# Two tiles multiplied from the raw residual behind norms 0, 2 and 3, rows of 2112 bytes, and another start for the FFN's region

## The chip, the core and the metric

The kernel runs on one core of a Trainium2 chip. TensorE (PE) multiplies, VectorE (DVE), ScalarE (ACT) and GpSimd (POOL) do the elementwise work, and SyncE (SP) issues the weight transfers. The metric is the device time in microseconds, the median of a few executions. Everything said of where time goes comes from one further execution that the hardware profiler recorded.

## What is computed

A decoder trunk of two layers over 512 tokens of width 1024, all in float32. Each layer has four sub-layers, and behind each of them a layer norm:

```python
def layer_norm(x, g, b):
    mu = mean(x); var = mean((x - mu) ** 2)
    return (x - mu) * rsqrt(var + EPS) * g + b

def swiglu(x, w_in, w_out):
    gate, up = split(x @ w_in, 2)
    return (silu(gate) * up) @ w_out

for l in range(2):
    x = layer_norm(ALPHA * x + 0.5 * swiglu(x, ffn1_in[l], ffn1_out[l]), ln1_g[l], ln1_b[l])   # norm 0
    x = layer_norm(ALPHA * x + hybrid_mixer(x, ...), ln2_g[l], ln2_b[l])                        # norm 1
    x = layer_norm(ALPHA * x + memory_cross_attn(x, mem, ...), ln3_g[l], ln3_b[l])              # norm 2
    x = layer_norm(ALPHA * x + 0.5 * swiglu(x, ffn2_in[l], ffn2_out[l]), ln4_g[l], ln4_b[l])   # norm 3
```

`hybrid_mixer` projects x to 17 tiles of 128 rows (named xa, ya, k, q, g, ca, cg) and to values, and runs a gated recurrence, a gated linear attention and a 31-tap convolution on them. The width of the FFN is 2816.

## The kernel before

**Layout.** Activations lie transposed: 128 features on the partitions, 512 tokens along the row. `x` is 8 tiles of 128x512 (KT = 8), the FFN's hidden layer 22 (FT = 22). A product in float32 is made of three passes in the type fp32r: every operand is a pair hi + lo, and a tile is hi·hi + hi·lo + lo·hi. `act_hi` and `act_lo` hold the pair of x, `h_hi` and `h_lo` that of the hidden layer, `w_hi` and `w_lo` that of the weights. A matmul takes 128x128 weights and a moving operand of 512 or, by halves of the tokens, 256 columns.

**Slots.** The weights come in 179 slots per layer, one slot per output tile (or half a tile of the FFN's second product). SP loads a slot into one of four buffers `raw`. ACT copies it to `w_hi` (L1120), POOL subtracts to `w_lo` (L468). There are two buffers of each, so ACT's copy for slot s waits until PE has finished slot s-2 (`slot_multiplied`), and both instructions stand in the queues of ACT and POOL in program order among that engine's other work. PE waits for `w_hi_made` at a tile's first matmul and for `slot_split` at its last third (`tile_of`, L547 to L553).

**The end of a stage.** DVE adds each output tile to the residual in `x` (`residual`, L1500), adds it to a sum (L1505) and its square, made by ACT (L1138), to a sum of squares (L1507). For norms 0, 2 and 3 the last tile, or the last two, are done by halves of the tokens, so that the norm of the first half can begin while PE multiplies the second. PE makes the means by a product with a constant (L686). ACT squares the mean (L1148) and takes the root (L1152); DVE makes variance and scale (L1516 to L1528), subtracts the mean and scales (L1552, L1558) two tiles at a time. ACT then applies gain and bias (L1158) and copies the pair of tiles to `act_hi` (L1173), and POOL subtracts to `act_lo` (L482).

**The start of the next stage.** `first_pair_by_halves` multiplies the first two slots (L608 hi·hi, L613 lo·hi, L618 hi·lo) with the half tiles of x in the order in which they arrive from that chain. The third slot on goes by `tile_of` with 512 columns. In the FFN, slots come in pairs, gate and up (`pair(i)`): ACT applies SiLU to the gate (L1199), DVE multiplies with the up tile (L1583) and splits into `h_hi` and `h_lo`. In the mixer the first slots are xa 0, xa 1, xa 2, cg 0, ca 0, k 0. ACT copies the xa tiles out of PSUM (L1288), DVE convolves them (L1640, L1645), waits for ca 0 (L1654) and goes through 24 taps of the long convolution (L1663, L1666).

**One region** holds the hidden layer (`h_hi`, `h_lo`) and, overlaid, everything of mixer and attention that isn't needed at the same time: `mem_hi`, `q_hi`, `q_lo`, `v_hi`, `pT_hi`, all of `tmp`. It is allocated last. By the sizes of the buffers ahead of it, and starts rounded to 32 bytes, it begins at byte 134368 of each partition, which is 32 bytes past a multiple of 64; every operand of a matmul in it begins there plus a multiple of 64. `act_hi`, `act_lo`, `w_hi` and `w_lo` begin at multiples of 64.

Of the kernel before, what the change touches and what calls it, by code (L numbers as in the profile page):

```python
# [22 lines left out]
F32 = mybir.dt.float32  # L23
# [6 lines left out]
LAYERS = 2  # L30
# [77 lines left out]

def x_count(layer, n, k, h=0):
    return KT + layer * XS + X_BASE[n] + h * KT + k + 1  # L110
# [24 lines left out]
MIX_STEPS = [("xa", 0, 0, None), ("xa", 1, 1, None), ("xa", 2, 0, ("xa", 0)),  # L135
# [27 lines left out]
EVAC = ([("xa", 0), ("xa", 1), ("xa", 2), ("cg", 0), ("k", 0), ("k", 1), ("q", 0), ("q", 1),  # L163
# [17 lines left out]
def hybrid_decoder(nc, x_in, mem_in, consts_in, vecs_in, mats_in, w_in1, w_out1, w_in2, w_out2,  # L181
                   w_mix, w_v, w_mixout, w_kv, w_q, w_o, out):
    ctx = ExitStack()
    with ctx:
# [5 lines left out]

        x = sb("x", [P, KT, SEQ])
        act_hi = sb("act_hi", [P, KT, SEQ], F32R)
        act_lo = sb("act_lo", [P, KT, SEQ], F32R)
# [5 lines left out]
        vecs = sb("vecs", [P, NV])  # L199
        mats = sb("mats", [P, 1024])  # L200
        small = sb("small", [P, 48])
        var = sb("var", [P, SEQ])
        block32 = sb("block32", [P, P])
        ends = sb("ends", [P, 2 * NCHUNK])
        norm_gain = sb("norm_gain", [P, DVT])
        lam = sb("lam", [P, 13 * AT])
# [22 lines left out]
        pT_lo = overlay("pT_lo", 14 * SEQ + SHIFT, [P, 2, SEQ])[:, :, :]  # L229
        region_end = ctx.enter_context(nc.sbuf_tensor("region", [P, 2 * FT * SEQ], F32))  # L230

        psum = ctx.enter_context(nc.psum_tensor("psum", [P, 8, SEQ], F32))

        ident = consts[:, C_ID:C_ID + P]
# [97 lines left out]

        evac = sem("evac")
# [129 lines left out]
        def _(pool):  # L463
# [15 lines left out]
            def split_x(layer, n, h, k):  # L479
                cols = HALVES[h]  # L480
                pool.wait_ge(x_hi_made, x_count(layer, n, k + 1, h))
                nc.gpsimd.tensor_tensor(act_lo[:, k:k + 2, cols], x[:, k:k + 2, cols],  # L482
                                        act_hi[:, k:k + 2, cols].bitcast(F32),
                                        ALU.subtract).then_inc(x_split, 2)

            def after_norm(layer, s, x_layer, n):

                split(layer, s)
                split_x(x_layer, n, 0, 0)
                split(layer, s + 1)  # L490
                for h in range(2):
                    for k in range(0 if h else 2, KT, 2):
                        split_x(x_layer, n, h, k)
# [5 lines left out]
            for layer in range(0, LAYERS):  # L499
# [5 lines left out]
                slots(layer, 2, S_MIX)  # L505
                after_norm(layer, S_MIX, layer, 0)
                slots(layer, S_MIX + 2, S_K + 2)
# [8 lines left out]
                slots(layer, S_IN[1] + 2, SLOTS)  # L516
# [3 lines left out]
        def _(pe):  # L520
# [84 lines left out]
            def first_pair_by_halves(layer, s, x_layer, n):  # L605

                def hi_by_hi(g, k, cols, start=False):
                    nc.tensor.matmul(psum[:, g, cols], weight(ring(layer, s + g), k)[0],  # L608
                                     act_hi[:, k, cols],
                                     start=start, stop=False)  # L610

                def lo_by_hi(g, k, cols):
                    nc.tensor.matmul(psum[:, g, cols], weight(ring(layer, s + g), k)[1],  # L613
                                     act_hi[:, k, cols],
                                     start=False, stop=False)

# [1392 lines left out]
```

## Time and profile before

| | us |
|---|---|
| median of three runs | 2272.5 (2272.23 to 2272.53) |
| the profiled execution, device time | 2275.68 |
| its span, first to last instruction | 2273.9 |
| PE busy | 2199.4 (97%) |
| granted TensorE clock, mean | 0.991 of full |

The page counts PE as busy in 97% of the span and ACT in 34%, DVE and POOL in under half. Some 75 us are left in which PE has nothing to multiply, and they lie at few places. A busy share says nothing of how fast the matmuls follow each other, so the spacing of their starts has to be read beside it. A row of the timeline stands for a run of equal instructions: start, time from the first start to the last end, and in brackets the idle time of the engine ahead of it and what ended it.

### The profile page before, as it was taken

The page shows a single profiled execution, that of the slowest core. Times are in us where ns is not written, and L with a number is a line of the kernel's source. Part 1 is how long each engine was busy: PE and PEld are TensorE (multiplying, and loading weights), DVE is VectorE, ACT ScalarE, POOL GpSimd, SP SyncE. Part 2 cuts the span into 40 slices and gives each one's busy share as a digit, 9 for nine tenths or more (in the row PEclk, how much of TensorE's full clock was granted, in tenths as well). Part 3 has the DMA queues.
Part 4 walks back from the last instruction along what each step waited for, and adds up shares of the span by engine and source line. Part 5 has one row for each costly group of instructions (what it writes and reads, how often), then busy time and mean ns, then how long its engine had stood idle before and what let it go on. Part 6 is the DMA issues. An engine that isn't in the chain of part 4 may idle for free. (4 is left out here: it accounts for less than half of the span.)

```text
span 2273.9 us, 26494 instructions
## 1 busy us (share of the span) xinstructions
PE 2199.4 (97%) x10932; PEld 1818.7 (80%) x10932; DVE 1044.4 (46%) x1108; ACT 783.4 (34%) x1066; POOL 998.8 (44%) x416
## 2 busy tenths in 40 slices
PE   7999999999999899999999999999999998999997
PEld 6888888788787788888878888887786887888886
DVE  2433234787735433332433332257877354333334
ACT  3322224735443422221333222246355334222223
POOL 5444444436432544444444444444265335444442
PEclk9999999999999999999999999999999999999999
DMA  4333322333322233332222333223243212333321
GB/s 165 100 95 96 111 99 56 86 101 103 111 84 65 66 100 95 96 114 92 72 91 93 102 96 114 87 65 84 84 118 105 83 65 70 98 94 101 111 90 50
DMA packets 96041, 210.89 MB, mean 93 GB/s; under 512 B 39344, under 2 KB 52016, under 8 KB 95664
## 3 DMA queue, kind: packets, MB, share of 16 engines
q1 hardware_dynamic: 93536, 205.55, 29.0%
q10 hardware_dynamic: 2384, 3.64, 0.5%
q8 instruction: 86, 1.41, 0.2%
q14 instruction: 35, 0.29, 0.0%
HBM read 207.06 MB, written 2.10 MB: 92 GB/s over the span
## 5 line engine op out<-in xcount | busy, mean ns | idle before, releaser
L468 POOL TENSOR_TENSOR w_lo<-raw,w_hi 128x1024 fp32r<-128x1024 f32 (+2 forms) x358 | 929.1, 2597 | 1228.2 <-ACT w_hi L1120 1228.0
L1120 ACT ACTIVATE w_hi<-raw 128x1024 fp32r<-128x1024 f32 (+2 forms) x358 | 401.5, 1122 | 1319.1 <-PE psum L553 1237.5
L547 PE MATMUL psum<-act_hi,w_hi 128*128 128x512 f32 x1840 | 726.1, 395 | 10.6 <-ACT w_hi L1120 4.1
L550 PE MATMUL psum<-act_lo,w_hi 128*128 128x512 f32 x1840 | 719.9, 391 | 0.0
L553 PE MATMUL psum<-act_hi,w_lo 128*128 128x512 f32 x1840 | 454.5, 389 | 0.0
L547 PEld LDWEIGHTS psum<-act_hi,w_hi 128*128 128x128 f32 x1840 | 347.6, 189 | 89.1 <-ACT w_hi L1120 4.7
L550 PEld LDWEIGHTS psum<-act_lo,w_hi 128*128 128x128 f32 x1840 | 347.8, 189 | 74.4 <-issue 2.4
L553 PEld LDWEIGHTS psum<-act_hi,w_lo 128*128 128x128 f32 x1840 | 345.3, 188 | 71.8
L1583 DVE TENSOR_TENSOR work<-work,psum 128x512 f32<-128x512 f32 x88 | 60.5, 688 | 611.4 <-PE psum L553 561.2
L547 PE MATMUL psum<-h_hi,w_hi 128*128 128x512 f32 x616 | 243.4, 395 | 0.0
L550 PE MATMUL psum<-h_lo,w_hi 128*128 128x512 f32 x616 | 243.1, 395 | 0.0
L1588 DVE TENSOR_TENSOR h_lo<-work,h_hi 128x512 fp32r<-128x512 f32 x88 | 237.5, 2698 | 6.5
L1500 DVE SCALAR_TENSOR_TENSOR x<-x,psum 128x512 f32<-128x512 f32 x56 | 38.5, 687 | 320.0 <-PE psum L553 319.9
L1507 DVE TENSOR_TENSOR work<-work 128x512 f32<-128x512 f32 x54 | 149.9, 2775 | 15.7 <-ACT work L1138 12.8
L553 PE MATMUL psum<-h_hi,w_lo 128*128 128x512 f32 x616 | 152.9, 395 | 0.0
L550 PEld LDWEIGHTS psum<-h_lo,w_hi 128*128 128x128 f32 x616 | 115.6, 188 | 28.2
L553 PEld LDWEIGHTS psum<-h_hi,w_lo 128*128 128x128 f32 x616 | 115.6, 188 | 28.2
L547 PEld LDWEIGHTS psum<-h_hi,w_hi 128*128 128x128 f32 x616 | 115.6, 188 | 27.9
L1666 DVE SCALAR_TENSOR_TENSOR psum<-tmp,vecs,psum 128x512 f32<-128x512 f32 x116 | 87.6, 755 | 9.2 <-issue 0.4
L1158 ACT ACTIVATE x<-x,vecs 128x256 f32<-128x256 f32 (+1 forms) x112 | 64.7, 620 | 21.2 <-DVE x L1558 16.1
L482 POOL TENSOR_TENSOR act_lo<-x,act_hi 128x512 fp32r<-128x512 f32 x40 | 51.4, 1292 | 19.3 <-ACT act_hi L1173 19.2
L1138 ACT ACTIVATE work<-x 128x512 f32<-128x512 f32 (+1 forms) x72 | 41.0, 571 | 44.1 <-DVE x L1510 37.8
(250 smaller groups left out, 2130.3 us busy)
## 6 DMA issues: line engine op xcount, KB each, us to landing
raw<-w_in SPq DMA_DIRECT2D x176, 512.0 KB, 3.5
raw<-w_out SPq DMA_DIRECT2D x64, 704.0 KB, 4.0
raw<-w_kv SPq DMA_DIRECT2D x32, 512.0 KB, 3.5
raw<-w_mix SPq DMA_DIRECT2D x26, 512.0 KB, 3.6
raw<-w_q SPq DMA_DIRECT2D x16, 512.0 KB, 3.6
raw<-w_o SPq DMA_DIRECT2D x16, 512.0 KB, 3.5
raw<-w_v SPq DMA_DIRECT2D x4, 768.0 KB, 4.1
raw<-w_mix SPq DMA_DIRECT2D x24, 128.0 KB, 3.2
```

The costliest lines, as they stand in the source:

```text
L468: nc.gpsimd.tensor_tensor(w_lo[:, n % SPLIT, 0:width], raw[:, n % RAW, 0:width], w_hi[:, n % SPLIT, 0:width].bitcast(F32), ALU.subtract).t ...
L482: nc.gpsimd.tensor_tensor(act_lo[:, k:k + 2, cols], x[:, k:k + 2, cols], act_hi[:, k:k + 2, cols].bitcast(F32), ALU.subtract).then_inc(x_s ...
L547: nc.tensor.matmul(o, hi, b_hi, start=start and k == 0, stop=False)
L550: nc.tensor.matmul(o, hi, b_lo, start=False, stop=False)
L553: last = nc.tensor.matmul(o, weight(r, k)[1], operand(k)[0], start=False, stop=stop and k == n - 1)
L1120: A(w_hi[:, n % SPLIT, 0:width], raw[:, n % RAW, 0:width], ACT.Copy).then_inc(w_hi_made, 1)
L1138: A(zsq(m)[:, cols], x[:, m, cols], ACT.Square).then_inc(z_squared, 1)
L1158: return A(x[:, k, cols], x[:, k, cols], ACT.Identity, bias=vec(c + 8), scale=vec(c))
L1507: V.tensor_tensor(zsqsum, zsqsum, zsq(m), ALU.add).then_inc(z_summed, 1)
L1583: V.tensor_tensor(h, work[:, i % 2, :], bank(2 * (i % 2) + 1), ALU.mult).then_inc(h_made, 1)
L1588: V.tensor_tensor(lo, h, hi.bitcast(F32), ALU.subtract).then_inc(h_split, 1)
L1666: V.scalar_tensor_tensor(total, u_pad[:, t, j:j + SEQ], w, total, ALU.mult, ALU.add)
```

## The change

It touches norms 0 and 2 of both layers and norm 3 of layer 0.

**Raw pair.** While the residual is being made, ACT also writes x·gain to a buffer z_hi (`raw_hi`) and DVE the rest x·gain − z_hi to z_lo (`raw_lo`), tile by tile, before any statistics are known. Behind each row of 512 tokens stand two more columns, gain and bias, which makes rows of 514 numbers; the row pitch is 528 numbers, 2112 bytes. `raw_pair` replaces `first_pair_by_halves`: it multiplies the first two slots with z, first half (256 columns) and second half (258), each half of each slot into a bank of its own. Since y = W·(x·gain)·scale − mean·scale·(W·gain) + W·bias, the two extra columns give what has to be subtracted and added, and `normed_sums` on DVE (and, for the gate, the bias of SiLU on ACT) turns the result into the tile that was wanted. ACT copies it out of PSUM first (`sums_of`).

**Second pair.** The third slot is multiplied by halves, as the normed x arrives (`second_pair`), and the fourth by `tile_of`. For norms 0 and 3 z lies in `act_hi` and `act_lo`, so the normed x goes to another place in the region first, is used there by slots three to five (in the FFN three to six), and is copied back by ACT (`returned`, eight copies of 128x1024) in between. For norm 2 z lies in the region and the normed x goes to `act_hi` as before.

**Order.** ACT's gain and bias of the first four tiles of the first half come before the square of the last tile, its copies after it; POOL's list is changed to match. In the mixer the convolution of xa 0 begins after both raw tiles have been normed. In the FFN the banks of the tiles move.

**Layout.** `act_hi` and `act_lo` get the pitch of 2112 bytes. The small buffers are allocated first, and one of 32 bytes stands ahead of the region, which now begins at byte 135424, a multiple of 64.

```diff
+ROW, PITCH = SEQ + 2, SEQ + 16
...
-        act_hi = sb("act_hi", [P, KT, SEQ], F32R)
+        acts_hi = sb("acts_hi", [P, KT, PITCH], F32R)
...
+        sb("to_64", [P, 8])
...
+            def raw_pair(layer, s, x_layer, n):
+                z_hi, z_lo = RAW_Z[n]
+                def half(j, h, between=None):
+                    r = ring(layer, s + j)
+                    cols = slice(HALF, ROW) if h else HALVES[0]
+                    o = psum[:, 2 * j + h, 0:HALF + 2 * h]
+                    for k in range(KT):
+                        pe.wait_ge(raw_hi_made, raw_part(x_layer, n, k, h))
+                        nc.tensor.matmul(o, weight(r, k)[0], z_hi[:, k, cols], ...)
+                        nc.tensor.matmul(o, weight(r, k)[1], z_hi[:, k, cols], ...)
+                        pe.wait_ge(raw_lo_made, raw_part(x_layer, n, k, h))
+                        last = nc.tensor.matmul(o, weight(r, k)[0], z_lo[:, k, cols], ...)
+                        if between and k == 5:
+                            between()
+                    return last
+                slot_ready(layer, s)
+                half(0, 0, lambda: stats_rest(x_layer, n, 1))
+                half(0, 1).then_inc(slot_multiplied, 1)
+                slot_ready(layer, s + 1)
+                half(1, 0)
+                half(1, 1).then_inc(slot_multiplied, 1)
+            def second_pair(layer, s, outs, x_layer, n):
...
+                hi_ready(layer, s)
+                pe.wait_ge(raw_sums_read, 2 * raw_norm(x_layer, n) + 1)
+                for h in range(2):
+                    hi_by_hi(h)
+                    if h == 0:
+                        hi_by_lo(0)
+                        slot_ready(layer, s)
+                    lo_by_hi(h)
+                hi_by_lo(1).then_inc(slot_multiplied, 1)
+                tile_of(layer, s + 1, outs[1], lambda k: (x_hi[:, k, :], x_lo[:, k, :]), KT)
...
+            def raw_hi(layer, n, m, cols):
...
+                A(z_hi[:, m, cols], x[:, m, cols], ACT.Identity,
+                  scale=vec(c + m)).then_inc(raw_hi_made, 1)
...
+                act.wait_ge(x_split, x_count(layer, 0, KT - 1, 1))
+                returned(0, range(0, 4))
+                A(xa_pad[:, 2, RG_K - 1:], read("xa", 2), ACT.Copy).then_inc(evac, 1)
+                returned(0, range(4, 6))
                 A(CC[0], read("cg", 0), ACT.Sigmoid).then_inc(evac, 1)
+                returned(0, range(6, 8)).then_inc(x_returned, 1)
...
                     V.tensor_tensor(zsqsum, zsqsum, zsq(m), ALU.add).then_inc(z_summed, 1)
+                    if later(layer, n):
+                        raw_lo(layer, n, m, 0, slice(0, SEQ))
...
+            def normed_sums(layer, n, j, to):
+                dve.wait_ge(raw_sums_read, 2 * raw_norm(layer, n) + j + 1)
...
+                V.scalar_tensor_tensor(t, psum[:, 6:8, HALVES[0]], minus_sums[:, j:j + 1], t,
+                                       ALU.mult, ALU.add)
+                dve.drain()
+                return V.tensor_tensor(t, t, psum[:, 4:6, HALVES[0]], ALU.mult)
```

PE at the start of the mixer of layer 0, behind norm 0, before. Its lines are L608 hi·hi, L613 lo·hi, L618 hi·lo, L686 the means:

```order
L753 MATMUL psum<-h_hi,w_lo 128x256 x11
L608 MATMUL psum<-act_hi,w_hi 128x256 [waits x_hi_made,w_hi_made]
L608 MATMUL psum<-act_hi,w_hi 128x256
L613 MATMUL psum<-act_hi,w_lo 128x256 [waits slot_split]
L613 MATMUL psum<-act_hi,w_lo 128x256
L608 MATMUL psum<-act_hi,w_hi 128x256 [waits x_hi_made]
...
L618 MATMUL psum<-act_lo,w_hi 128x256 [waits x_split]
```

The same place in the change, where L673, L675 and L678 are the three passes of the raw pair and L731 the means:

```order
L810 MATMUL psum<-h_hi,w_lo 128x256 x11
L673 MATMUL psum<-acts_hi,w_hi 128x256 [waits raw_hi_made,slot_split]
L675 MATMUL psum<-acts_hi,w_lo 128x256
L678 MATMUL psum<-acts_lo,w_hi 128x256 [waits raw_lo_made]
...
L731 MATMUL psum<-x,consts 128x256 [waits z_added]
L731 MATMUL psum<-work,consts 128x256 [waits z_squared]
L673 MATMUL psum<-acts_hi,w_hi 128x256 [waits raw_hi_made]
```

The first matmuls now wait for the raw operand, which depends on the residual alone, and the means stand behind 18 of them instead of behind 8.

ACT at the end of the same norm, the second half of the tokens, before (L1158 gain and bias, L1173 the copy to `act_hi`, L1144 the table of SiLU, L1288 xa 0 out of PSUM):

```order
L1158 ACTIVATE x<-x,vecs 128x256 x2
L1173 ACTIVATE act_hi<-x 128x2x256
L1158 ACTIVATE x<-x,vecs 128x256 x2
L1173 ACTIVATE act_hi<-x 128x2x256
L1144 ACT_TABLE_LOAD
L1144 ACTIVATE small<-small 128x1
L1120 ACTIVATE w_hi<-raw 128x1024
L1288 ACTIVATE tmp<-psum 128x512
```

And in the change (L1232 gain and bias, L1276 the copy, L1281 to L1283 `sums_of`, L1184 a slot's `w_hi`, L1321 a copy back):

```order
L1232 ACTIVATE x<-x,vecs 128x256 x2
L1276 ACTIVATE x_hi<-x 128x2x256
L1184 ACTIVATE w_hi<-raw 128x1024
L1232 ACTIVATE x<-x,vecs 128x256 x2
L1276 ACTIVATE x_hi<-x 128x2x256
L1281 ACTIVATE small<-psum 128x2
L1282 ACTIVATE tmp<-psum 128x256
L1283 ACTIVATE tmp<-psum 128x256
L1218 ACT_TABLE_LOAD
L1218 ACTIVATE small<-small 128x1
L1321 ACTIVATE acts_hi<-x_hi 128x2x512 x4
L1184 ACTIVATE w_hi<-raw 128x1024
```

Two copies of weights and two evacuations now stand among the steps of the norm, and four copies back ahead of the weights of the fifth slot.

DVE in the residual of norm 2, layer 0, at its first tiles, before:

```order
L1495 MEMSET work 128x1024
L1500 SCALAR_TENSOR_TENSOR x<-x,psum 128x512
L1505 TENSOR_TENSOR work<-work,x 128x512
L1507 TENSOR_TENSOR work<-work 128x512
L1500 SCALAR_TENSOR_TENSOR x<-x,psum 128x512
```

And in the change, where L1664 and L1667 are `raw_lo`:

```order
L1674 MEMSET work 128x1024
L1681 SCALAR_TENSOR_TENSOR x<-x,psum 128x512
L1686 TENSOR_TENSOR work<-work,x 128x512
L1688 TENSOR_TENSOR work<-work 128x512
L1664 TENSOR_TENSOR z_lo<-vecs,z_hi 128x8x2
L1667 SCALAR_TENSOR_TENSOR z_lo<-x,vecs,z_hi 128x512
L1681 SCALAR_TENSOR_TENSOR x<-x,psum 128x512
```

The raw part of a tile is made before the next tile is added to the residual.

## Rows read from the trace of the kernel before

**Rows 1.** Who PE waited for: us in total, times, longest.
```profile
PE psum L608 <- ACT act_hi L1173: 13.4, 20, 1.8
...
PE psum L618 <- POOL act_lo L482: 9.0, 5, 2.5
```

**Rows 2.** Stretch behind norm 0: PE, PEld, DVE, ACT, POOL busy, granted clock, DMA.
```profile
380.70:399.50 18.80, 15.26 (x103) 13.93 (x101) 11.11 (x19) 15.48 (x28) 11.98 (x10) 0.91 0.24 56
```

**Rows 3.** PE's timeline behind norm 0, layer 0: start, length, idle ahead.
```profile
380.73 0.41 PE L608 MATMUL psum<-act_hi,w_hi 128*128 128x256 f32 x2
...
410.54 0.39 PE L547 MATMUL psum<-act_hi,w_hi 128*128 128x512 f32 x1
```

**Rows 4.** The same behind norm 2, layer 0.
```profile
752.23 0.75 PE L1072 MATMUL psum<-q_hi,w_lo 128*128 128x256 f32 x5
754.80 0.47 PE L608 MATMUL psum<-act_hi,w_hi 128*128 128x256 f32 x2 [1.82 <-ACT act_hi L1173]
...
786.78 0.39 PE L547 MATMUL psum<-act_hi,w_hi 128*128 128x512 f32 x1
```

**Rows 5.** The same behind norm 3, layer 0.
```profile
1130.60 0.28 PE L608 MATMUL psum<-act_hi,w_hi 128*128 128x256 f32 x1
...
1152.33 0.79 PE L547 MATMUL psum<-act_hi,w_hi 128*128 128x512 f32 x1 [3.17 <-ACT w_hi L1120]
...
1175.69 0.39 PE L547 MATMUL psum<-act_hi,w_hi 128*128 128x512 f32 x1
```

**Rows 6.** PE's timeline, third passes of whole tiles: with act, h, q, mem.
```profile
62.30 1.98 PE L553 MATMUL psum<-act_hi,w_lo 128*128 128x512 f32 x8
67.74 1.98 PE L553 MATMUL psum<-act_hi,w_lo 128*128 128x512 f32 x8
...
344.36 2.73 PE L553 MATMUL psum<-h_hi,w_lo 128*128 128x512 f32 x11
352.06 2.73 PE L553 MATMUL psum<-h_hi,w_lo 128*128 128x512 f32 x11
...
730.40 2.02 PE L553 MATMUL psum<-q_hi,w_lo 128*128 128x512 f32 x8
...
742.66 1.12 PE L1072 MATMUL psum<-q_hi,w_lo 128*128 128x256 f32 x8
```

**Rows 7.** ACT's timeline behind norm 0, second half of the tokens.
```profile
392.15 1.08 ACT L1158 ACTIVATE x<-x,vecs 128x256 f32<-128x256 f32 x2
393.30 0.63 ACT L1173 ACTIVATE act_hi<-x 128x512 fp32r<-128x512 f32 x1
...
395.63 1.28 ACT L1144 ACT_TABLE_LOAD   x1
```

**Rows 8.** Groups by line and form: count, busy, mean ns.
```profile
L547 PE MATMUL psum<-h_hi,w_hi 128*128 128x512 f32 x616 | 243.4, 395 | 0.0
...
L1120 ACT ACTIVATE w_hi<-raw 128x1024 fp32r<-128x1024 f32 x290 | 307.1, 1059 | 947.9 <-PE psum L553 866.3 <-PE psum L571 34.2 <-issue 15.8
...
L468 POOL TENSOR_TENSOR w_lo<-raw,w_hi 128x1024 fp32r<-128x1024 f32 x290 | 705.8, 2436 | 954.8 <-ACT w_hi L1120 954.5
```

**Rows 9.** DVE and POOL at the first tiles of norm 2's residual, layer 0.
```profile
715.79 2.68 DVE L1507 TENSOR_TENSOR work<-work 128x512 f32<-128x512 f32 x1
718.39 0.67 DVE L1500 SCALAR_TENSOR_TENSOR x<-x,psum 128x512 f32<-128x512 f32 x1
...
715.32 5.41 POOL L468 TENSOR_TENSOR w_lo<-raw,w_hi 128x1024 fp32r<-128x1024 f32 x2 [20.49 <-ACT w_hi L1120]
```

**Rows 10.** DVE in the mixer of layer 0: ca 0, and the end of the taps.
```profile
416.19 0.69 DVE L1654 TENSOR_TENSOR tmp<-tmp,psum 128x512 f32<-128x512 f32 x1 [5.95 <-PE psum L553]
...
440.03 0.70 DVE L1687 SCALAR_TENSOR_TENSOR psum<-psum,tmp 128x512 f32<-128x512 f32 x1 [3.16 <-ACT tmp L1312]
```

**Rows 11.** Windows of 3.3 us before and in the drop of the clock behind norm 0.
```profile
387.60:390.90 3.30, 3.30 (x18) 3.30 (x17) 3.06 (x6) 2.06 (x4) 1.66 (x3) 0.50 0.63 110
384.00:387.40 3.40, 0.88 (x8) 0.77 (x7) 3.33 (x5) 2.67 (x6) 3.40 (x3) 1.00 0.15 32
```

More of the change, by code:

```diff
@@ L106, in group, with later, raw_part, raw_norm @@
     return layer * GROUPS + G_BASE[n] + h + 1
+ROW, PITCH = SEQ + 2, SEQ + 16
+RAW_NORMS = (0, 2, 3)
+PART_BASE, PARTS = {0: 0, 2: 9, 3: 19}, 28
+def later(layer, n):
+    return n in RAW_NORMS and (layer, n) != (LAYERS - 1, 3)
+def raw_part(layer, n, k, h=0):
+    part = k if k < WHOLE[n] or h == 0 else KT + k - WHOLE[n]
+    return layer * PARTS + PART_BASE[n] + part + 1
+def raw_norm(layer, n):
+    return layer * len(RAW_NORMS) + RAW_NORMS.index(n)
+def norm_of(layer, f):
+    if f:
+        return layer, 2
+    return (layer - 1, 3) if layer else None
+def hidden_bank(layer, f, i, g):
+    return 2 * ((i + (1 if norm_of(layer, f) else 0)) % 2) + g
+def out_bank(layer, f, m, h=0):
+    if norm_of(layer, f):
+        return 1 if h else 2 + m % 2
+    return 3 if h else m % 2
 def x_count(layer, n, k, h=0):
@@ L515, in _ @@
                 after_norm(layer, S_IN[1], layer, 2)
-                slots(layer, S_IN[1] + 2, SLOTS)
+                slots(layer, S_IN[1] + 4, SLOTS)
         @block.tensor
@@ L1194, in ffn @@
                 s0 = layer * SLOTS + S_IN[f]
+                raw = norm_of(layer, f)
                 for i in range(FT):
+                    if raw and i == 0:
+                        act.wait_ge(raw_normed, raw_norm(*raw) + 1)
+                        A(work[:, 0, :], work[:, 0, :], ACT.Silu,
+                          bias=sums[:, 1:2]).then_inc(gate_silu, 1)
+                        continue
                     w_hi_of(s0 + 2 * i + SPLIT)
@@ L1198, in ffn @@
                         act.wait_ge(h_made, base + i - 1)
-                    A(work[:, i % 2, :], bank(2 * (i % 2)), ACT.Silu).then_inc(gate_silu, 1)
+                    if raw and not f and i == 1:
+                        act.wait_ge(x_split, x_count(*raw, KT - 1, 1))
+                        returned(3, range(0, 4))
+                    A(work[:, i % 2, :], bank(hidden_bank(layer, f, i, 0)),
+                      ACT.Silu).then_inc(gate_silu, 1)
                     w_hi_of(s0 + 2 * i + 1 + SPLIT)
+                    if raw and not f and i == 1:
+                        returned(3, range(4, 8)).then_inc(x_returned, 1)
                     if f == 0 and i in (4, 5):
@@ L1565, in norm_by_halves @@
                         added_b()
+                    if later(layer, n):
+                        for m in range(WHOLE[n], KT):
+                            raw_lo(layer, n, m, h, HALVES[h])
                     dve.wait_ge(mean_squared, group(layer, n, h))
@@ L1582, in ffn @@
                     dve.wait_ge(gate_silu, base + i + 1)
-                    V.tensor_tensor(h, work[:, i % 2, :], bank(2 * (i % 2) + 1),
-                                    ALU.mult).then_inc(h_made, 1)
+                    if raw and i == 0:
+                        V.scalar_tensor_tensor(h, work[:, 3, :], sums[:, 3:4], work[:, 0, :],
+                                               ALU.add, ALU.mult).then_inc(h_made, 1)
+                    else:
+                        V.tensor_tensor(h, work[:, i % 2, :], bank(hidden_bank(layer, f, i, 1)),
+                                        ALU.mult).then_inc(h_made, 1)
                     dve.drain()
```

326 lines of the change are left out of this document (209 added, 117 removed), and 2 rows, old and new, of the table MIX_STEPS.

## Prediction

> **What bounds the kernel now.** I read the page's busy shares first: PE 97%, everything else far below. So the time is PE's, and two questions are left: where PE stands idle, and how densely its matmuls follow each other. The list of waits answers the first: of what PE waited for, the halves of x that arrive out of a norm are the largest kind, 13.4 us for act_hi and 9.0 us for act_lo [rows 1]. The windows show the place: behind norm 0 PE is busy for 15.26 of 18.80 us, and ACT for 15.48 [rows 2]. There PE follows the chain of the norm on ACT and DVE. The timeline gives each place's price. I measure from the last weight of the stage to the first matmul of the fifth slot, since the change rebuilds the first four: behind norm 0, 380.73 to 410.54, 29.8 us [rows 3]; behind norm 2, 752.82 (five halves of 0.12 from 752.23) to 786.78, 34.0 us [rows 4]; behind norm 3, where ACT also issues the vector loads of layer 1 and keeps the third slot waiting for 3.17 us, 1130.60 to 1175.69 for six slots, 45.1 us [rows 5]. Layer 1 repeats the first two within 0.2 us.
>
> The third view is the spacing. With act as the moving operand, 24 matmuls of 512 columns take 67.74 − 62.30 = 5.44 us, 226.7 ns each; with h, 33 take 352.06 − 344.36 = 7.70 us, 233.3 ns each; with q, (2.02 − 0.39)/7 = 233 ns [rows 6]. Nothing waits in any of the three. 256 columns take (1.12 − 0.28)/7 = 120 ns even with q [rows 6]. So whole tiles whose operand lies in the region are 6.6 ns per matmul slower.
>
> **Part 1, PE behind the norms.** The work itself, if nothing waits: 96 halves at 120 ns, 11.5 us, and the means among them, which I put at 0.9, 12.4 us, as before; then one slot by halves, 48 × 0.12 = 5.8 us, in place of 24 × 0.2267 = 5.4, and one whole slot, 5.4. That is 23.6 us against the 29.8 measured. Two columns more at 2.4 GHz are 0.8 ns, on 240 matmuls 0.2 us, left out.
>
> Now norm 0, step by step, with the durations of [rows 7, 8]: gain and bias of two tiles 1.08, copy 0.63, w_hi 1.06, w_lo 2.4, table 1.3; evacuating a raw tile I put at 1.0 (three short ACT reads). The raw operand of tiles 0 to 6 is ready long before, that of tile 7's second half two short instructions after its residual, at some 383.0, and PE wants it at 386. So PE runs from 380.73 through the raw pair without a wait, to 393.1. That is where the change gains: L608's and L618's waits in this stretch go. What is late next is ACT. Its list (two weight copies and two evacuations among eight pairs of tiles) puts w_hi of the third slot at 393.1, that of the fourth at 397.6, and the copy of the last pair of the second half at 399.3. PE waits 0.5 us for w_lo of the third slot at 395.6 and then, at 397.5, some 1.9 us for that last pair. It ends the third slot at 401.5 and the fourth at 406.95. 26.2 us, a saving of **3.6** in layer 0 and 3.8 in layer 1.
>
> Norm 2: the same list from 752.82, with three more waits. w_lo of the first slot is ready only at 753.55 (it was hidden behind L608's first waits); the means wait for the second halves of tiles 6 and 7, which DVE can't add before some 756.7 behind its norm of the first half, and ACT squares and scales them one by one, 1.5 us; ACT hands over w_hi of the third slot 0.9 us late. 30.4 us, a saving of 3.6. Against that stands a loss ahead of the norm. `raw_lo` of tile 0 stands in DVE's queue before the residual of tile 1 and has two operands in SBUF. L1507, which has two also, took 2.68 us while POOL ran, against 0.68 elsewhere [rows 9]; `raw_lo` meets POOL's second subtraction, which lasts to 720.7 [rows 9]. So the residual of tile 1 moves from 718.4 to some 721.7, and PE, which is at tile 3 by 721.2 and needs it, waits 1.2 us. Net **2.4** per layer. The Trainium skill ("SBUF — State Buffer", Who interferes with whom) says so too: a VectorE instruction with two SBUF inputs contends with a GpSimd one that reads SBUF, and the later one fully blocks. By that rule the wait is sure; were it free, this term would be 3.6.
>
> Norm 3: as norm 0 up to 1156.8. ACT's table, vector loads (some 4 us, which are behind the wait of 3.17 now) and SiLU put w_hi of the fifth slot 0.9 us late, and four copies back of 1.06 put that of the sixth 0.4 late. Six slots end at 1168.9 instead of 1175.7: **6.7**, most of it the 3.17 us wait and what stands behind it.
>
> Sum 3.6 + 3.8 + 2.4 + 2.4 + 6.7 = **18.9 us**.
>
> **Part 2, what the rest of the mixer makes of it.** Eight copies back (8.5 us) and two weight slots bring ACT to 414.7 before k 0 may start; PE wants k 0 at 415.6, so they are covered by 0.9 us, and beyond that they cost one for one. DVE norms both raw tiles first, which ends at 403.8, and has its three convolutions (3.3 each) done at 413.9; it used to have 5.95 us idle ahead of ca 0 at 416.19 [rows 10]. The long taps begin at 416.9 as before, and their end had 3.16 us idle behind it, waiting for ACT [rows 10]. So DVE can follow PE by those 3.2 us. I take nothing off.
>
> **Part 3, the region.** 22 tiles in two FFNs of two layers: three passes of 616 [rows 8], 1848 matmuls with h, and 6 whole tiles × 24 × 2 = 288 with q. If the 6.6 ns come from the start 32 bytes past a multiple of 64, they go: 2136 × 6.6 ns = **14.1 us**, all on PE's path, as PE doesn't wait in those stages. For it speaks that h and q, in the region, are slow and act, outside and on such a multiple, isn't [rows 6]. Below, the bound is nothing. Above, mem and v would add some 1.5, left out. The Trainium skill ("SBUF — State Buffer", Specifications) gives a line of 16 bytes; byte 134368 is already at one, so by it the term would be zero. No row shows it.
>
> **Part 4, the clock.** Behind norm 0 PE was busy 0.88 of 3.40 us, and then had half the clock for 3.3 us [rows 11]: 1.2 in place of 2.4 GHz. In it 18 halves fit, where 3.30/0.12 = 27 would at the full clock: 1.1 us lost. Whole tiles, all column time, can lose up to half of such a stretch, 1.7. I count 1.6 for a drop that PE's own work fills. The waits left over (1.9, and 1.5 and 2.0 behind norm 2) are shorter than the 2.52 that went before it, but not by much. In the before the drops lay beside waits and cost little. I take 1.5 drops, **+2.5 us**; bounds 0 and 8.
>
> **The sum.** 2275.7 − 18.9 − 14.1 + 2.5 = 2245.2 on the profiled execution, which is 3.2 above the median of the runs: 2242.
>
> **Rivals.**
> 1. The region's new start changes nothing: the 6.6 ns belong to the distance of the region from the weights or to something else in it. The rows can't tell start from place, since nothing in the region begins at a multiple of 64 and no operand outside it begins off one. For the start speaks that the excess is one fixed amount per matmul, with h as with q. Time: 2242 + 14 = 2256.
> 2. The saving is given back in the mixer or in new waits: the copies back or DVE's later convolutions reach PE (each microsecond of ACT past 0.9 costs one, in two layers), drops of the clock in all five places. Up to 10 of the 18.9 go: 2252.
> 3. The new pitch slows the other operand. Before, every row of act begins at the same remainder of any power of two up to 2048; at 2112 they step by 64. If what counts is a boundary of 128 bytes or the place of moving against stationary operand, each second row of act may be slow. By the code 5520 whole matmuls have act as moving operand (4 × 42 slots of the FFNs and 2 × 31 of mixer and attention, 24 each); half of them × 6.6 ns is 18 us, and 2260. If the step itself costs 6.6 ns on every one, 36 us: **2278, slower**. The point from which the whole change loses is 5.5 ns per matmul with act. Against it: all starts stay multiples of 64.
> 4. The raw pair doesn't run ahead, because its operand is late (raw_lo behind POOL on DVE, at each tile): then the 18.9 shrink to the 3 or 4 of norm 3, and 2257 is left.
>
> **How the numbers follow.** Forecast 0.53; rival 1 0.18; rival 2 0.12; rival 3 at 2260 0.05 and at 2278 0.06; rival 4 0.06. Its own range is 2236 to 2250 (no drop of the clock, PE's waits 0.5 shorter at five places; all bounds upward). The range for 8 in 10 reaches to rival 1 and beyond: 2233 to 2261. A measurement of this kernel tells 0.2% (4.5 us) from no change. Faster by that 0.88, within it 0.05, slower 0.07.
>
> **What would show it.** In the changed profile: the raw pair's lines without waits behind norms 0 and 3, and 12.4 us from its first matmul to the third slot's; a wait of some 2 us at the third slot for ACT's copy; one of 1.2 at the fourth tile of norm 2's residual; 24 matmuls with act in 5.44 us still, and 33 with h in 7.48 instead of 7.70. If h stays at 7.70, part 3 is wrong; if act's tiles take 5.6, rival 3 is right. If PE waits at k 0, or DVE's first decay (L1687 before) comes less than 3 us earlier, the mixer takes the saving back.

## The result

| | before | changed |
|---|---|---|
| median of four runs | 2272.5 us (2272.23 to 2273.72) | 2259.05 us (2258.05 to 2260.27) |
| span of the profiled execution | 2273.9 | 2256.2 |
| granted TensorE clock, mean | 0.991 | 0.997 |

The ratio is 0.994, 95% interval 0.9923 to 0.9957. The change gains 13.5 us, not the forecast's 30.5. The time lies inside the range, at the upper end, near rival 3's first case. The norms gave a little more than forecast, the region two thirds of its term, and the new pitch of the act operands took some 19 us back.

**Where PE stood idle.** The stretch behind norm 0 in the changed kernel, to be read against [rows 2]: length, busy time of PE, PEld, DVE, ACT, POOL, granted clock, DMA.

```profile
383.00:402.00 19.00, 17.25 (x140) 16.74 (x140) 11.40 (x24) 16.93 (x34) 14.51 (x10) 1.00 0.33 82
```

PE is busy for 17.25 of 19.00 us, before for 15.26 of 18.80, and the clock is not lowered. PE's timeline there, against [rows 3] (start, length, idle ahead and what ended it):

```profile
382.71 0.40 PE L810 MATMUL psum<-h_hi,w_lo 128*128 128x256 f32 x2
382.94 0.28 PE L673 MATMUL psum<-acts_hi,w_hi 128*128 128x256 f32 x1
...
395.24 1.10 PE L699 MATMUL psum<-x_hi,w_hi 128*128 128x256 f32 x8
...
400.94 0.50 PE L699 MATMUL psum<-x_hi,w_hi 128*128 128x256 f32 x2 [1.58 <-ACT x_hi L1276]
...
403.17 0.40 PE L605 MATMUL psum<-x_hi,w_hi 128*128 128x512 f32 x1
...
408.68 0.39 PE L605 MATMUL psum<-x_hi,w_hi 128*128 128x512 f32 x1
```

The raw pair takes 395.24 − 382.94 = 12.3 us without a wait, and the fifth slot begins 25.7 us after the last weight where it was 29.8. What is left is the wait for ACT's last copy. The list of waits (total, times, longest), whose first kinds of before [rows 1] are gone, shows it in all five places, with those that the forecast named:

```profile
PE psum L699 <- ACT x_hi L1276: 4.9, 3, 1.7
...
PE psum L605 <- ACT w_hi L1184: 3.9, 4, 1.0
PE psum L699 <- ACT acts_hi L1276: 3.2, 2, 1.6
```

**How densely the matmuls follow.** The third passes of whole tiles, against [rows 6]:

```profile
58.25 2.00 PE L611 MATMUL psum<-acts_hi,w_lo 128*128 128x512 f32 x8
63.78 2.00 PE L611 MATMUL psum<-acts_hi,w_lo 128*128 128x512 f32 x8
...
339.63 2.68 PE L611 MATMUL psum<-h_hi,w_lo 128*128 128x512 f32 x11
347.19 2.68 PE L611 MATMUL psum<-h_hi,w_lo 128*128 128x512 f32 x11
```

Two starts of the same pass are one tile apart: 24 matmuls with act take 5.53 us instead of 5.44; 33 with h take 7.56 instead of 7.70. Averaged over all such tiles that no wait and no drop of the clock interrupts, it is 230.3 ns each instead of 226.7, and 228.9 instead of 233.3. Nothing waits in either. The counts come from the groups:

```profile
L605 PE MATMUL psum<-acts_hi,w_hi 128*128 128x512 f32 x1744 | 691.8, 397 | 6.8 <-ACT tmp L1552 3.0
L605 PE MATMUL psum<-h_hi,w_hi 128*128 128x512 f32 x616 | 241.3, 392 | 0.0
```

So 3 × 1744 matmuls × 3.6 ns = 18.8 us lost with act, and 2136 (h and q) × 4.4 ns = 9.4 us gained.

### The profile page after: what moved, and what is told of

It is laid out like the page before. It is cut to its first block and busy times, and to the rows that moved or that the text cites. A ratio compares the mean times of both kernels' runs of the same rounds, so it can differ in the third digit from the quotient of the medians.

```text
span 2256.2 us, 26951 instructions
## 1 busy us (share of the span) xinstructions
PE 2191.8 (97%) x11052; PEld 1811.8 (80%) x11052; DVE 1088.1 (48%) x1194; ACT 834.4 (37%) x1168; POOL 1003.7 (44%) x416
## 5 line engine op out<-in xcount | busy, mean ns | idle before, releaser
L1184 ACT ACTIVATE w_hi<-raw 128x1024 fp32r<-128x1024 f32 (+2 forms) x358 | 401.6, 1122 | 1249.9 <-PE psum L611 1174.1
L605 PE MATMUL psum<-acts_hi,w_hi 128*128 128x512 f32 x1744 | 691.8, 397 | 6.8 <-ACT tmp L1552 3.0
L608 PE MATMUL psum<-acts_lo,w_hi 128*128 128x512 f32 x1744 | 684.7, 393 | 0.0
L611 PE MATMUL psum<-acts_hi,w_lo 128*128 128x512 f32 x1744 | 436.7, 392 | 0.0
L605 PEld LDWEIGHTS psum<-acts_hi,w_hi 128*128 128x128 f32 x1744 | 328.2, 188 | 87.2 <-issue 3.9
L608 PEld LDWEIGHTS psum<-acts_lo,w_hi 128*128 128x128 f32 x1744 | 328.1, 188 | 75.7 <-issue 2.4
L611 PEld LDWEIGHTS psum<-acts_hi,w_lo 128*128 128x128 f32 x1744 | 327.4, 188 | 72.8
L608 PE MATMUL psum<-h_lo,w_hi 128*128 128x512 f32 x616 | 241.1, 391 | 0.0
L1681 DVE SCALAR_TENSOR_TENSOR x<-x,psum 128x512 f32<-128x512 f32 x56 | 38.4, 686 | 292.8 <-PE psum L611 292.3
L1688 DVE TENSOR_TENSOR work<-work 128x512 f32<-128x512 f32 x54 | 146.9, 2721 | 14.8 <-ACT work L1212 12.3
L608 PEld LDWEIGHTS psum<-h_lo,w_hi 128*128 128x128 f32 x616 | 115.7, 188 | 25.2
L1232 ACT ACTIVATE x<-x,vecs 128x256 f32<-128x256 f32 (+1 forms) x112 | 64.5, 624 | 18.9 <-DVE x L1741 13.8
L1686 DVE TENSOR_TENSOR work<-work,x 128x512 f32<-128x512 f32 x54 | 48.6, 900 | 5.3 <-issue 0.4
```

The lines of the kernel that those rows point to most:

```text
L605: nc.tensor.matmul(o, hi, b_hi, start=start and k == 0, stop=False)
L608: nc.tensor.matmul(o, hi, b_lo, start=False, stop=False)
L611: last = nc.tensor.matmul(o, weight(r, k)[1], operand(k)[0], start=False, stop=stop and k == n - 1)
L1184: A(w_hi[:, n % SPLIT, 0:width], raw[:, n % RAW, 0:width], ACT.Copy).then_inc(w_hi_made, 1)
L1232: return A(x[:, k, cols], x[:, k, cols], ACT.Identity, bias=vec(c + 8), scale=vec(c))
L1686: V.tensor_tensor(zsum, zsum, x[:, m, :], ALU.add)
```

## Experiments on the layout: which address counts

**Undo and do one part alone.** Three kernels move one thing in the kernel before; a fourth gives it the new pitch and nothing else. `b_region_128` and `b_region_64`:

```diff
         lam = sb("lam", [P, 13 * AT])
+        sb("to_line", [P, 8])      # b_region_64: [P, 24]
```

> The kernel before with 32 unused bytes ahead of the FFN's middle region, so that the region (h, q, v) starts 0 bytes past a 128-byte line (before: 96 past, 32 past a 64-byte line); w_hi, w_lo and the act operands stay where they are, 0 past a 128-byte line; nothing else changes. Forecast's Part 3: the h and q matmuls of 512 columns go from 233.3 ns start to start to 226.8, 2136 of them, so 14 us less: 2258.5. Rival (only 4.5 ns are to be had, as in the changed kernel): 228.9 ns, 9.7 us less, 2263. Rival (a 64-byte line brings nothing by itself, the gain of the changed kernel came from elsewhere): 2272.5.

> The same with 96 unused bytes, so that the region starts 64 bytes past a 128-byte line. If a 64-byte line is what counts (forecast), the h and q matmuls run as in the kernel with 32 bytes, near 227 ns and 2258.5. If it is the place against 128 bytes, they run slower than there, some 229 to 231 ns, 2263 to 2267.

Measured: 2272.87 us (ratio 1.0001, 0.9992 to 1.001) and 2271.93 (0.9992, 0.9982 to 1.0001). h keeps its 7.70 us a tile in both:

```profile
344.82 2.73 PE L554 MATMUL psum<-h_hi,w_lo 128*128 128x512 f32 x11
352.52 2.73 PE L554 MATMUL psum<-h_hi,w_lo 128*128 128x512 f32 x11
```

A start at a 64-byte line, or at a 128-byte line, brings nothing by itself. So the cause that part 3 of the prediction assumed falls.

`b_front_64` moves x, act and the weights together:

```diff
+        sb("front", [P, 16])
         x = sb("x", [P, KT, SEQ])
...
         lam = sb("lam", [P, 13 * AT])
+        sb("to_same", [P, 16])
```

> The kernel before with 64 unused bytes ahead of x, so that x, the act operands, w_hi and w_lo all start 64 bytes past a 128-byte line instead of on it; the region stays 96 past one. If the place of w or act against 128 bytes counts (in the changed kernel both stand 64 past), the act matmuls go from 226.8 to 229 to 230.5 ns, 1760 of them, 4 to 7 us for each 2.2 to 3.7 ns times 1760, so 2276 to 2279. If only the 64-byte line or only the pitch counts: 226.8 ns and 2272.5.

Measured: 2275.13 us (1.0013, 1.0004 to 1.0023); act 226.7 ns as before, h 234.3. The place of act or w by itself doesn't count either: act keeps its speed, and the 2.3 us are about what 1 ns more on 2136 matmuls with h and q gives.

`b_pitch_2112`:

```diff
-        act_hi = sb("act_hi", [P, KT, SEQ], F32R)
+        act_hi = sb("act_hi", [P, KT, SEQ + 16], F32R)[:, :, 0:SEQ]
```

and the same for `act_lo`.

> The kernel before with the rows of the two act operands 2112 bytes apart instead of 2048, so that they start in turn 0 and 64 bytes past a 128-byte line; w_hi, w_lo and the region stay 0 and 96 past one. If the pitch is what slowed the act matmuls of the changed kernel (226.8 to 230.4 ns, 5280 matmuls of 512 columns in 24s): 230.4 ns here too, 19 us more, 2291.5. If every second row is slow only: half of that, 2282. If it was the place of w: 226.8 ns and 2272.5.

Measured: 2292.16 us (1.0087, 1.0071 to 1.0104), 19.4 us more. A tile with act takes 5.53 us, as in the changed kernel:

```profile
58.24 2.00 PE L553 MATMUL psum<-act_hi,w_lo 128*128 128x512 f32 x8
63.77 2.00 PE L553 MATMUL psum<-act_hi,w_lo 128*128 128x512 f32 x8
```

5520 × 3.6 ns is 19.9. The pitch alone accounts for the whole loss.

**Theory D: the distance between the moving and the stationary rows.** The stationary operand is the 128x128 block of weights that a matmul holds, the moving one the rows that stream past it. The buffers' places follow from their sizes. Before, act_hi starts at byte 32896 and w_hi at 90240: their distance, 57344, is a multiple of 256. h_hi starts at 134368, 44128 bytes behind w_hi, 96 past a multiple of 256. Of the four kernels above only `b_pitch_2112` changed act's distance, and none brought h's to zero: it was 128, 192 and 160 in the first three. In the changed kernel it is 64. `b_rel_0` brings it to 0 by 160 bytes ahead of the region; `b_w_64` takes act's to 192 by 64 bytes between act and w:

```diff
+        sb("to_256", [P, 40])      # b_rel_0: ahead of the region
...
+        sb("front", [P, 16])       # b_w_64: ahead of w_hi, and 64 bytes ahead of the region
```

> The kernel before with 64 unused bytes between the act operands and the weights' buffers: the act operands keep their addresses and their pitch of 2048, w_hi and w_lo move by 64 bytes (the region by 128, so that its distance from w goes from 96 to 160 past a multiple of 256). Theory D, formed from the first four runs: what counts is the distance between the moving rows and the stationary rows, modulo 256 bytes: 0 gives 226.9 ns, 64 gives 228.9, 96 to 192 give 233.3 to 234.3. Act's distance goes from 0 to 192 here: 233.3 ns instead of 226.9, 5280 matmuls, 34 us more, 2306 to 2309. Rival (each row's own address counts, act's is unchanged): 226.9 ns, 2273.

> The kernel before with 160 unused bytes ahead of the region, so that the distance from w_hi to h_hi and to q_hi is a multiple of 256 bytes (before: 96 past one); nothing else moves. The region starts 0 past a 128-byte line, as it did with 32 unused bytes, which brought nothing. Theory D: h and q matmuls go from 233.3 to 226.9 ns, 2136 of them, 13.7 us less, 2259. Rival (only the region's own address against a line of 128 counts, or nothing here): 233.3 ns, 2272.5.

Measured: `b_w_64` 2309.24 us (1.0159, 1.0144 to 1.0174), `b_rel_0` 2256.7 (0.993, 0.9915 to 0.9945). The first pair of rows is act in `b_w_64`, 5.60 us a tile or 233.3 ns, although act itself hasn't moved; the second is h in `b_rel_0`, 7.48 us or 226.7 ns:

```profile
59.08 2.03 PE L555 MATMUL psum<-act_hi,w_lo 128*128 128x512 f32 x8
64.68 2.03 PE L555 MATMUL psum<-act_hi,w_lo 128*128 128x512 f32 x8
```
```profile
341.82 2.66 PE L554 MATMUL psum<-h_hi,w_lo 128*128 128x512 f32 x11
349.30 2.66 PE L554 MATMUL psum<-h_hi,w_lo 128*128 128x512 f32 x11
```

Theory D holds on both sides: `b_rel_0`'s region stands on a 128-byte line as `b_region_128`'s did, and only the second is at the right distance from the weights.

**The same in the changed kernel.** `a_pitch_2304` takes a pitch of 2304 bytes, a multiple of 256; `a_both` also brings the region to a multiple of 256 from the weights; `a_region_96` drops the change's own 32 bytes.

```diff
-ROW, PITCH = SEQ + 2, SEQ + 16
+ROW, PITCH = SEQ + 2, SEQ + 64
...
-        sb("to_64", [P, 8])
+        sb("to_256", [P, 56])      # a_both alone; a_region_96: nothing here, pitch as changed
```

> The changed kernel with operand rows of 2304 bytes instead of 2112; the weights move by 3072 bytes, the region stays 64 past a multiple of 256 from them. Theory D: every act row is then a multiple of 256 bytes from the weights, 226.9 ns instead of 230.3, 5200 to 5280 matmuls, 18 us less than the changed kernel: 2241. h stays at 228.9. Rival (any pitch other than 2048 is slow): 230 ns and 2259.

> The changed kernel with rows of 2304 bytes and 192 more unused bytes ahead of the region, so that h and q are a multiple of 256 bytes from the weights too. Theory D: act 226.9 ns and h, q 226.9 instead of 228.9: 18 + 4.4 us less than the changed kernel, 2236.5. Rival (h was at its best already at a 64-byte line): 2241.

> The changed kernel without its 32 unused bytes ahead of the region: the part of the change on the 64-byte line undone, and nothing else. The region then starts 32 bytes past a 64-byte line, and its distance from the weights goes from 64 to 32 past a multiple of 256 bytes. By the forecast's Part 3 h and q go back to 233.3 ns: 2136 times 4.4 ns is 9.4 us more than the changed kernel, 2268.5. By theory D what counts is the distance: no run so far has had 32, it lies between 0 (226.8 ns) and 64 (228.9 ns), so 226.8 to 228.9, the same or up to 4.5 us less, 2254.5 to 2259.

Measured: `a_pitch_2304` 2238.68 us (0.985, 0.9835 to 0.9865), `a_both` 2234.9 (0.9831, 0.9814 to 0.9847), `a_region_96` 2267.5 (0.9974, 0.9964 to 0.9984). The first two came out as theory D had them, act at 226.7 ns in both, h at 228.9 and 226.7. The rows are act in `a_pitch_2304`, 5.44 us a tile, and h in `a_region_96`, 7.70:

```profile
58.03 1.98 PE L611 MATMUL psum<-acts_hi,w_lo 128*128 128x512 f32 x8
63.47 1.98 PE L611 MATMUL psum<-acts_hi,w_lo 128*128 128x512 f32 x8
```
```profile
340.83 2.73 PE L611 MATMUL psum<-h_hi,w_lo 128*128 128x512 f32 x11
348.53 2.73 PE L611 MATMUL psum<-h_hi,w_lo 128*128 128x512 f32 x11
```

The third kernel didn't: at a distance of 32, h takes 233.3 ns, the full excess, so theory D's guess that 32 lies between 0 and 64 was wrong, and the 2268.5 that part 3's rule gave for this kernel was close, for another reason than its own. The 32 bytes are worth some 8 us in the changed kernel because they bring the distance to 64.

All runs together, ns from one matmul of 512 columns to the next with the weights stationary, means over the undisturbed whole tiles:

| distance past a multiple of 256 bytes | ns | seen in |
|---|---|---|
| 0 | 226.7 | act before; h in `b_rel_0`, `a_both` |
| 32 | 233.3 | h in `a_region_96` |
| 64 | 228.9 | h in the changed kernel |
| 96 | 233.3 | h before |
| 128 | 233.3 | h in `b_region_128` (q 232.5) |
| 160 | 234.3 | h in `b_front_64`, `b_w_64` |
| 192 | 233.3 | h in `b_region_64`; act in `b_w_64` |

With a pitch of 2112 the rows of act stand at 0, 64, 128 and 192 in turn; the mean of the table's four values is 230.6, and 230.3 is what they take. What in the hardware makes it so (PE reads both operands out of SBUF, and the next weights are loaded while a tile streams) was not tried, and stays open. All rows of the weights lie a multiple of 256 bytes from each other, so the runs can't tell whether the weights in use or those being loaded next are the ones that count.

## Experiments on the norms and the clock

`a_both` against `b_rel_0` is the change without the two address effects, since whole tiles with act and h run at 226.7 ns in both: 2256.7 − 2234.9 = 21.8 us. By how much `a_both` leads in PE's timeline, and what each place gave:

| place | lead, us | the place alone | forecast |
|---|---|---|---|
| end of the first FFN | −0.4 | | |
| behind norm 0, layer 0 | 3.8 | 4.2 | 3.6 |
| third tile of the attention's output | 5.8 | 2.0, of it 1.8 the clock | 0 |
| its last whole tile | 4.4 | −1.4 | −1.2 |
| behind norm 2, layer 0 | 8.95 | 4.55 | 3.6 |
| behind norm 3 | 16.35 | 7.4 | 6.7 |
| behind norm 0, layer 1 | 20.75 | 4.4 | 3.8 |
| third tile of the attention's output | 19.2 | −1.6, the clock | 0 |
| its last whole tile | 17.9 | −1.3 | −1.2 |
| behind norm 2, layer 1 | 21.2 | 3.3 | 3.6 |

Two rows hold a drop of the clock that the place doesn't name: the base had one behind norm 2 in layer 0 and one behind norm 3, and they are priced below. The mixer takes nothing: the lead behind norm 0 is 3.8 us still at the end of the values' projection.

**The clock.** The kernel before had the granted clock at half (1.2 GHz) in eight stretches (leaving out the very end), 30.7 us in all: three of them behind the waits of norms 0 and 3, one of these of 6.8 us, two behind norm 2, three in the mixer and the attention. The changed kernel had it in one of 3.4 us, in the attention of layer 1. `b_fill` asks what that is worth, by keeping PE at work in the waits of the old code:

```diff
                 for k in range(0, 4, 2):
+                    if k and n != 2:
+                        for j in range(11):
+                            nc.tensor.matmul(bank(2), weight(ring(layer, s), 0)[0],
+                                             w_hi[:, ring(layer, s) % SPLIT, 0:SEQ],
+                                             start=True, stop=True)
                     x_lo(0, k)
```

> The kernel before with the region at a multiple of 256 bytes from the weights, and in the boundaries behind norms 0 and 3 (three of the five) 11 extra matmuls of 512 columns into an unused PSUM bank, in the 2.8 us in which PE waits between its first and its second pair of lo operands; nothing waits less and the results are the same. It asks what of the changed kernel's gain came from TensorE's clock alone: in the base the clock fell to 1.2 GHz for 3.4 us just behind that wait (384.3, 1503.8) or for 6.8 and 3.4 us (1128.4, 1145.4). If the drops follow the wait and cost what the matmuls in them lose, they go, and the boundaries end 1 to 2 us earlier each: 3 to 6 us less, 2251 to 2254. If the drops go but PE is waiting for the norm there anyway: 0, 2256.7. If the drops do not follow the wait, they stay, and the 11 matmuls cost up to 1 us each time: 2257 to 2260.

Measured: 2258.26 us (0.993, 0.9913 to 0.9947; its runs lie between 2254.13 and 2260.18), no faster than its base. The windows behind norm 0, of the base and of `b_fill`:

```profile
380.90:384.20 3.30, 0.78 (x7) 0.62 (x6) 3.23 (x5) 2.57 (x6) 3.30 (x3) 1.00 0.09 18
384.30:387.70 3.40, 3.40 (x19) 3.40 (x18) 3.08 (x6) 2.14 (x5) 1.76 (x3) 0.50 0.72 130
```
```profile
380.90:384.20 3.30, 3.25 (x17) 2.45 (x17) 3.22 (x5) 2.61 (x6) 3.30 (x3) 1.00 0.01 1
384.30:387.70 3.40, 3.36 (x28) 3.16 (x27) 3.01 (x7) 2.10 (x4) 2.22 (x2) 1.00 0.85 152
```

With PE busy for 3.25 us instead of 0.78 the drop behind it is gone, as are those at 1128.4 and 1503.8 (that at 1145.4 stays; it lies behind another wait, for the third slot, which has no extra matmuls), and 28 matmuls stand where 19 stood. Yet the last eight halves of the pair start no earlier: 395.12 in the base, 395.56 in `b_fill`, which was 0.41 us behind already in the first FFN.

```profile
395.12 1.12 PE L619 MATMUL psum<-act_lo,w_hi 128*128 128x256 f32 x8
```
```profile
395.56 1.12 PE L619 MATMUL psum<-act_lo,w_hi 128*128 128x256 f32 x8
```

PE only waits later for the same halves of x: its waits for ACT go from 11.0 to 16.0 us.

```profile
PE psum L609 <- ACT act_hi L1174: 11.0, 16, 1.8
```
```profile
PE psum L609 <- ACT act_hi L1179: 16.0, 26, 1.8
```

Where PE is the bound, a drop costs. `b_fill` has two that its base lacks (1747.1, at the attention's first query tile, and 1873.4, behind the attention's output), and it falls back by 1.4 us at the first and 1.2 at the second. The drop at 1145.4, which `b_fill` left in place, costs too. In the base:

```profile
1144.76 0.50 PE L548 MATMUL psum<-act_hi,w_hi 128*128 128x512 f32 x1 [2.96 <-ACT w_hi L1121]
...
1150.14 1.98 PE L554 MATMUL psum<-act_hi,w_lo 128*128 128x512 f32 x8
```

The 16 matmuls between the two rows take 5.38 us, where 16 × 0.2267 is 3.63: 1.75 us lost, and PE waits for nothing more before the next norm that could hide it. So a stretch of 3.4 us was worth 0 beside a wait for the norm at the three places tried, 1.2 behind norm 2, and 1.4 to 1.8 in dense work, right behind the wait for a slot too; and where in dense work they fall differs from kernel to kernel. In the pair of the table the clock is 1.8 + 1.2 + 1.75 − 1.6, some 3 us of the 21.8. The 1.2 is the base's drop behind norm 2 in layer 0, where the stretch from the last weight to the third slot's end takes 28.4 us, and 27.2 in layer 1 without one.

**The wait that is left.** ACT rounds the fourth slot's weights ahead of the copy for which PE waits. `a_w_later` (on `a_both`) puts them behind it:

```diff
-                    if k == 4:
-                        w_hi_of(next_s + 3)
+                w_hi_of(next_s + 3)
                 sums_of(1)
```

> The kernel with rows of 2304 bytes and the region at a multiple of 256 from the weights, with ACT's rounding of the fourth slot's weights (1.1 us, L1184) put behind the last copy of the normed operand instead of ahead of it, in all five boundaries. PE waits 1.5 to 1.9 us there for that copy (third slot, second half). If the weights' rounding ahead of it is the cause: 1.1 us off each wait, 5 us less, 2229.5 to 2230. If the copy would be late anyway (the affine steps wait for VectorE), or the wait only moves to the third slot's residual product on GpSimd's operand: 0 to 2 us less, 2233 to 2235.

Measured: 2233.48 us (0.9822, 0.9805 to 0.9838), 1.4 under `a_both`, which the two intervals can't tell from nothing; in the traces the span is 1.0 shorter. The waits for the copy fall from 7.9 to 3.1 us, and two others come:

```profile
PE psum L605 <- ACT w_hi L1184: 4.7, 4, 1.8
...
PE psum L699 <- ACT x_hi L1276: 1.9, 3, 0.6
PE psum L699 <- ACT acts_hi L1276: 1.2, 2, 0.6
PE psum L712 <- POOL x_lo L538: 1.2, 3, 0.5
...
PE psum L712 <- POOL acts_lo L538: 0.5, 2, 0.3
```

POOL's subtraction for the same half was nearly as late as the copy, and behind norm 3 PE now waits 1.76 us, instead of 0.88, for the fifth slot's weights, which stand behind ACT's table and vector loads. The second expectation was the right one.

**The wait in front of norm 2.** The changed kernel's DVE, POOL and PE there, against [rows 9]:

```profile
713.88 2.75 DVE L1688 TENSOR_TENSOR work<-work 128x512 f32<-128x512 f32 x1
716.55 2.38 DVE L1664 TENSOR_TENSOR z_lo<-vecs,z_hi 128x16 fp32r<-128x16 f32 x1
718.85 0.74 DVE L1667 SCALAR_TENSOR_TENSOR z_lo<-x,vecs,z_hi 128x512 fp32r<-128x512 f32 x1
719.51 0.67 DVE L1681 SCALAR_TENSOR_TENSOR x<-x,psum 128x512 f32<-128x512 f32 x1
713.40 5.49 POOL L523 TENSOR_TENSOR w_lo<-raw,w_hi 128x1024 fp32r<-128x1024 f32 x2 [20.28 <-ACT w_hi L1184]
```
```profile
720.24 0.50 PE L605 MATMUL psum<-q_hi,w_hi 128*128 128x512 f32 x1 [1.02 <-DVE x L1681]
```

An operation on 16 numbers takes 2.38 us, and ends when POOL's second subtraction does, at 718.9. `a_lo_later` puts it at the fourth tile:

```diff
-                if m == 0:
+                if m == 3:
                     V.tensor_tensor(z_lo[:, :, SEQ:ROW], ...
```

> The same base with the small VectorE operation on the two extra columns (L1664, 16 numbers a partition, 2.37 us at 709.05 behind the first tile of the attention's residual) put at the fourth tile instead of the first. If it is what makes PE wait 1.0 us at the third tile there: 1.0 us off in each layer, 2 us less, 2233. If VectorE has no slack at the fourth tile either, the wait comes back at the seventh tile or at the norm: 0, 2235, and no more than 1 us slower.

Measured: 2234.04 us (0.9828, 0.9813 to 0.9843), the same as `a_both` within 1 us; PE's waits for L1681, ahead of the fourth tile (the expectation says the third), go from 2.1 to 1.8. The wait passed to the next operation with two operands in SBUF:

```profile
709.99 2.75 DVE L1688 TENSOR_TENSOR work<-work 128x512 f32<-128x512 f32 x1
712.66 2.88 DVE L1667 SCALAR_TENSOR_TENSOR z_lo<-x,vecs,z_hi 128x512 fp32r<-128x512 f32 x1
...
726.58 0.16 DVE L1664 TENSOR_TENSOR z_lo<-vecs,z_hi 128x16 fp32r<-128x16 f32 x1
```

It is not that operation, then, but whichever of DVE's operations with two operands in SBUF meets POOL's subtraction: the small one took 0.16 us with POOL at rest and 2.38 with it running, L1667 took 0.74 and 2.88. The rule of the Trainium skill ("SBUF — State Buffer", Who interferes with whom) that the forecast quoted is borne out by these durations.

## Why the prediction was off, step by step

- **Part 1** was right in kind and in size. The raw pair ran without a wait in 12.3 us (12.4 forecast), PE waited 1.6 for the last copy (1.9), 0.9 for the fifth slot behind norm 3 (0.9), 1.0 ahead of the fourth tile of norm 2's residual (1.2); behind norm 2 the means waited 1.2 (1.5) and the third slot 0.2 (0.9) for its weights. The five boundaries gave 23.9 us where 21.3 were forecast, the residual took 2.7 instead of 2.4: 21.2 against 18.9. Some 3 us of the 23.9 are drops of the clock that the base had and the change hadn't; the lengths that the forecast started from held such drops too (756.2, 1152.1), so its terms priced them without saying so. The operation of DVE that met POOL was the small one on the two extra columns, not `raw_lo`'s main one as forecast, at nearly the same cost.
- **Part 2** held: the lead stays through the mixer.
- **Part 3** is a term mis-sized by a wrong cause. 6.6 ns were there to be had, as `b_rel_0` shows (16 us), but by the distance from the weights. The changed kernel got 4.4 of them, by standing 64 past a multiple of 256, and 9.4 us instead of 14.1. Rival 1 had named the distance as a reason to expect nothing at all; it was worth part of the sum. The step that failed in the working is the inference from one slow and one fast operand to one property, the start against 64 bytes, when they differed in at least two. The zero that the forecast drew from the Trainium skill's line of 16 bytes ("SBUF — State Buffer", Specifications) is what the start alone brought (`b_region_128`, `b_region_64`); that line says nothing of a pair of operands, and the changed kernel's 9.4 us come from the pair.
- **Rival 3** is what happened, and is the step that failed most. The forecast kept act's 226.7 ns in its sum, so it put the pitch at nothing, and gave the case 0.05 (0.11 with its slower form), with "all starts stay multiples of 64" as the reason against. The pitch cost 18.8 us. The second of the two mechanisms that the rival offered, "the place of moving against stationary operand", was the true one. That its 18 us, and its 2260, came out so near is in part luck: it let every second row lose 6.6 ns, where the rows lose 0, 2.2, 6.6 and 6.6 in turn, and in its total a region term 4.7 too high stands against norms and clock 4.8 too low. The arithmetic could have been done beforehand: before, act and w were 57344 bytes apart, a multiple of 256, h and w 44128, which is not one, and the pitch gives up the first.
- **Part 4** had the wrong sign. The changed kernel lost no clock at the norms. Of the drops there before, those beside a wait for the norm cost nothing, as `b_fill` shows, but not all did: the one behind norm 3's wait for a slot cost 1.75 us, and one behind norm 2 1.2. With the rest the change gained some 3 us of clock in the pair compared, where the forecast had it lose 2.5.

From these: 21.2 + 9.4 − 18.8 = 11.8 us, where 13.5 were measured; the 1.7 between are within what the runs tell (the interval of the ratio reaches 3.9 us to either side). Halves of 256 columns with an operand in the region also follow 2.1 ns faster at a distance of 64 than at 96, which on 528 with h and 384 with mem would be some 2 us; no kernel separates that. Of the forecast, 17.0 us are missing: 18.8 the pitch and 4.7 the region, less 4.8 that norms and clock gave beyond it and the 1.7 left over.

The best kernels of this study are `a_both`, 2234.9 us, the change with a pitch and a region that stand at multiples of 256 bytes from the weights, and `a_w_later`, 2233.5 us, with one step moved besides; the ratios to the kernel before, 0.9831 and 0.9822, don't tell the two apart.

## What to carry to other kernels

Read how fast the matmuls follow each other, operand by operand, before and after any change of a buffer's size, order or pitch: here 32 unused bytes were worth some 8 us and 16 words of padding in a row cost 19, with no wait anywhere in the trace to show it. When two operands differ in speed, write down every way in which their addresses differ, relative to the weights too, and move one thing at a time. And a lowered clock is worth counting only where PE doesn't go on to wait for the same engine anyway: beside the waits for a norm it cost nothing, right behind a wait for one slot's weights 1.75 us.

## What the runs showed of the hardware that was not expected

- The spacing of fp32r matmuls of 512 columns with the weights stationary depends on the distance between moving and stationary rows, modulo 256 bytes: 226.7 ns at 0, 228.9 at 64, 232.5 to 234.3 at the other distances seen.
- 256 columns rank the distances otherwise. With h it is 119.8 ns at 0 (`b_rel_0`), 116.7 at 32 (`a_region_96`), 117.8 at 64 (the changed kernel), 119.9 at 96 (before), 118.6 at 128 (`b_region_128`) and 115.3 at 192 (`b_region_64`). The distance that is best for whole tiles isn't best for halves.
- Eleven matmuls in a wait removed the drop of the clock right behind it in all three places where they stood, and in none of them did the boundary end more than 0.1 us earlier.
